# TensorE's code for an expert item: gate/up products grouped by parity, second parts behind them

**Profiler page.** One profiled execution on the slowest core, in us unless ns is written; L12 is line 12 of the kernel. 1 busy time (PEld: TensorE's weight loads), 2 busy tenths in 40 slices (PEclk: granted clock), 3 DMA queues, 4 the chain that ended last, 5 costly groups with the idle time before them and its releaser, 6 DMA issues.

```text
span 1292.7 us, 17645 instructions
## 1 busy us (share of the span) xinstructions
PE 1094.8 (85%) x6296; PEld 557.6 (43%) x6297; DVE 349.0 (27%) x841; ACT 186.1 (14%) x376; POOL 4.6 (0%) x13
## 2 busy tenths in 40 slices
PE   7999978899977769678899997899999877766685
PEld 5676543344432334233577653444444333332232
DVE  0764650111111111112366453112012111111113
ACT  3233310000010000001323330011001000001000
POOL 0000000000000000000000000000000000000000
PEclk9999998899998889889899998899999988888888
DMA  9914399899999999999931534177999999999995
GB/s 374 390 66 177 130 425 426 365 417 426 427 426 430 427 428 427 428 400 421 419 158 66 194 130 199 74 317 315 426 404 429 428 428 427 428 428 427 428 402 221
DMA packets 37032, 444.65 MB, mean 344 GB/s; under 512 B 4352, under 2 KB 4608, under 8 KB 6144
## 3 DMA queue, kind: packets, MB, share of 16 engines
q1 hardware_dynamic: 35840, 439.91, 81.4%
q0 software_dynamic: 1152, 4.19, 0.8%
HBM read 443.04 MB, written 1.05 MB: 344 GB/s over the span
## 4 chain that ended last, share of the span: by engine, by line
PE 58%; DMA 36%; issue 4%; DVE 2%; ACT 0%; DVEq 0%; SPq 0%
DMA ring<-in_w_down_dram 36%; PE lo L613 13%; PE lo L625 10%; PE acc L524 9%; PE acc L502 5%; PE lo L600 5%; PE lo L732 3%; PE acc L588 3%; PE acc L690 2%; PE lo L588 1%; PE acc L566 1%; PE lo L554 1%; PE acc L486 1%; PE lo L790 1%; PE lo L543 1%
## 5 line engine op out<-in xcount | busy, mean ns | idle before, releaser
L625 PE MATMUL lo<-ring,work 128*32 128x512 f32 x2096 | 265.1, 652 | 135.0 <-DMA ring<-in_w_down_dram 118.4
L613 PE MATMUL lo<-ring,work 128*64 128x512 f32 x800 | 184.2, 617 | 27.8 <-issue 22.8
L625 PEld LDWEIGHTS lo<-ring,work 128*32 128x32 f32 x2096 | 71.2, 116 | 306.5 <-issue 169.8
L600 PEld LDWEIGHTS lo<-work,h 128*128 128x128 f32 x1152 | 144.2, 201 | 71.3 <-issue 65.0
L600 PE MATMUL lo<-work,h 128*128 128x128 f32 x1152 | 162.6, 292 | 3.6 <-DVE work L1357 1.9
L613 PEld LDWEIGHTS lo<-ring,work 128*64 128x64 f32 x800 | 59.4, 142 | 147.5 <-issue 142.9
L524 PE MATMUL acc<-ring 128*128 128x256 f32 x512 | 120.9, 392 | 0.0
L524 PEld LDWEIGHTS acc<-ring 128*128 128x128 f32 x512 | 99.6, 197 | 20.5 <-issue 7.4
L1072 ACT ACTIVATE work<-lo 64x512 f32<-64x512 f32 x24 | 14.2, 593 | 487.6 <-PE lo L625 487.6
L1436 DVE COPY work<-lo 128x512 f32<-128x512 f32 x24 | 16.6, 692 | 219.2 <-PE lo L625 219.2
L690 PE MATMUL acc<-work 64*128 64x512 f32 x264 | 65.6, 615 | 0.0
(11 more groups left out here) (195 smaller groups left out, 712.0 us busy)
## 6 DMA issues: line engine op xcount, KB each, us to landing
ring<-in_w_gate_dram SPq DMA_DIRECT2D x64, 2048.0 KB, 17.8
ring<-in_w_up_dram SPq DMA_DIRECT2D x64, 2048.0 KB, 24.6
ring<-in_w_down_dram SPq DMA_DIRECT2D x48, 2048.0 KB, 23.5
ring<-in_w_in_dram SPq DMA_DIRECT2D x24, 1024.0 KB, 26.1
work<-in_w_down_dram SPq DMA_DIRECT2D x16, 1024.0 KB, 25.5
ln_gb<-in_w_down_dram SPq DMA_DIRECT2D x16, 1024.0 KB, 27.5
ring<-in_w_out_dram SPq DMA_DIRECT2D x8, 1024.0 KB, 28.8
ln_gb<-in_ln_dram POOLq DMA_DIRECT2D x8, 512.0 KB, 11.4
```

The costliest lines, as they stand in the source:

```text
L600: mm = nc.tensor.matmul(lo[:, 2 + k // 4, (k % 4) * P:(k % 4 + 1) * P], h[:, t, k * P:(k + 1) * P], place_t[:, t], start=(k % 4 == 0 and t ...
L613: mm = nc.tensor.matmul(lo[half * W:(half + 1) * W, bank, :], lhsT, slot[:, at:at + 512], start=start, stop=stop, skip_group_check=True)
L625: return nc.tensor.matmul(lo[at * T:(at + 1) * T, bank, :], lhsT, slot[:, col:col + 512], start=start, stop=stop, skip_group_check=True)
```

**Timings so far.**

| what | value |
|---|---|
| median of 3 runs | 1293.19 us (1289.43 to 1295.51) |
| span of the profiled execution | 1292.7 us |
| TensorE matmuls | 1094.8 us busy (85%) |
| TensorE weight loads (overlap them) | 557.6 us (43%) |
| VectorE, ScalarE | 349.0 us (27%), 186.1 us (14%) |
| bytes read from HBM | 443.04 MB, 344 GB/s over the span |
| queue q8, instructions | 26 packets, 0.43 MB |
| chain that ended last | TensorE 58%, DMA 36%, "issue" 4% |

**Reference program.**

```python
def expert_block(args):
    xblk, e = args
    a = jax.nn.silu(xblk @ w_gate[e]) * (xblk @ w_up[e])
    return a @ w_down[e]
yb = lax.map(expert_block, (xb, blk_e)).reshape(rows, D)
out = jnp.zeros((T + 1, D)).at[row_tok].add(yb * row_gate[:, None])[:T]
```

**Patch.** The branches of an item are arranged in another order. Before, the kind of item is asked first, and its two first parts (even, odd) and its second part stand together. After, parity is asked first: the three even first parts stand behind the head of the loop, then the three odd ones, and then, behind a second set of tests on the kind, the wide, the tiny and the narrow second part. The products themselves, their waits and their signals are the same.

```diff
@@ -928,29 +928,33 @@
                     odd_up_full = pe.snap(l * (16 * (HALF_TURNS - 1)) + expert * 8 + 8)
                     downs = (odd, full, pe.snap(l * (32 * (HALF_TURNS - 1)) + expert * 16 + 32), odd_full)
                     pe.wait_ge(xg_ready, turn)
-                    with pe.If(kind < TINY_KINDS):
-                        with pe.If(odd < 1):
+                    with pe.If(odd < 1):
+                        with pe.If(kind < TINY_KINDS):
                             tiny_gate_up(EVEN, UP, even_full, even_full)
                         with pe.Else():
-                            tiny_gate_up(ODD, ODD_UP, odd_full, odd_up_full)
-                        tiny_item(downs, g, turn)
-                    with pe.Else():
-                        with pe.If(kind < NARROW_KINDS):
-                            with pe.If(odd < 1):
+                            with pe.If(kind < NARROW_KINDS):
                                 narrow_matrix(0, 0, EVEN, even_full)
                                 narrow_matrix(1, 1, UP, even_full)
                             with pe.Else():
+                                wide_matrix(0, 0, EVEN, even_full)
+                                wide_matrix(1, 2, UP, even_full)
+                    with pe.Else():
+                        with pe.If(kind < TINY_KINDS):
+                            tiny_gate_up(ODD, ODD_UP, odd_full, odd_up_full)
+                        with pe.Else():
+                            with pe.If(kind < NARROW_KINDS):
                                 narrow_matrix(0, 0, ODD, odd_full)
                                 narrow_matrix(1, 1, ODD_UP, odd_up_full)
-                            narrow_item(downs, g, turn)
-                        with pe.Else():
-                            with pe.If(odd < 1):
-                                wide_matrix(0, 0, EVEN, even_full)
-                                wide_matrix(1, 2, UP, even_full)
                             with pe.Else():
                                 wide_matrix(0, 0, ODD, odd_full)
                                 wide_matrix(1, 2, ODD_UP, odd_up_full)
-                            wide_item(downs, g, turn)
+                    with pe.If(kind > NARROW_KINDS - 1):
+                        wide_item(downs, g, turn)
+                    with pe.Else():
+                        with pe.If(kind < TINY_KINDS):
+                            tiny_item(downs, g, turn)
+                        with pe.Else():
+                            narrow_item(downs, g, turn)
                     pe.wait_ge(plan_ready, l + 2)
                     pe.sem_inc(passed, 1)
```

**Estimate beforehand.** Late in a loop the weight stream (428 GB/s) sets the time; early, TensorE's late slot freeing does. Layer 1 at -5 to +3 us and layer 2 at -6 to +5 sum to about -3: 1290 us, range 1280 to 1301.

**After the run.** Run time stayed within half a per cent, up by 0.46%.

The changed kernel took 1297.92 us (median of 5 runs, 1296.13 to 1300.75) against 1293.19 us before: ratio 1.0046, 95% interval 1.0027 to 1.0066. It is slower by about 4.7 us. The profiled executions span 1299.1 and 1292.7 us, 6.4 us apart.

What follows compares the result with a forecast made beforehand.

Steps and rivals of the forecast that it cites:

- what kind of wait it is: TensorE's waits on issue in both layer loops: code fetched at first use, once per layer, roughly 3.3 us for each piece.
- the sum for layer 1: Layer 1's stream changes by -5 to +3 us: 6.14 us wait lost, first item's far jump to its second part added.
- The lost wait: Layer 1, ahead of the first even narrow item: its 6.14 us wait goes, its code lying shortly behind the head.
- the term: Each layer's first item jumps beyond the odd block: one to three pieces, 3.3 to 10 us, less 1 to 2 us.
- the reading: Layer 1, 200 to 260 us: the stream moves 394 GB/s instead of 428, a loss of about 4.8 us.
- the first wait: Layer 2, 7.79 us ahead of an even narrow item: about one or two pieces of it go, 3.3 to 6.6 us.
- The way to slower: Jumps to second parts and between tests cost two more pieces per layer: 13 us, 1306 us; slower by over 0.5%: 0.21.

**Why the prediction was wrong.**

**The main cause, in short.** TensorE waits when it jumps for the first time in a layer to code that lies far from what it has read. The change makes these waits 23.6 us in place of 12.8 in layer 1, chiefly by putting the tiny and the narrow second part far behind (9.68 and 7.88 us, where there was none), and 5.7 in place of 11.3 in layer 2. Layer 1's loop becomes 12.2 us longer and layer 2's 5.3 us shorter; the kernel takes 1297.92 us instead of 1293.19. With the wide second part alone moved from between the first parts and the other second parts to the end, the changed kernel takes 1285.02 us, against 1292.23 us of the kernel before on that chip (0.9925, interval 0.9898 to 0.9952).

**Right: what kind of wait it is.** The prediction read the waits on "issue" as code fetched at its first use in a layer, paid once. That is shown: 64 matmul calls that never run, put between the tiny first parts and the tiny second part of the kernel before, made it 1.0124 times as long (1.0088 to 1.0161), while two more executed tests in each item changed nothing (1.0007, 0.9993 to 1.002). The instruction queue's packets show it too; q8 is taken for TensorE's queue, as its packets are 26 before, 28 after and 33 with the calls that never run, while those of q14 stay 14. The changed kernel from 178 to 250 us (queue: packets, MB, share of 16 engines), while layer 1's first three items run:

```profile
q8 instruction: 9, 0.15, 0.8%
q14 instruction: 1, 0.01, 0.0%
```

From 250 to 600 us, in all other items of that layer, q8 has no packet and the answer holds these queues alone:

```profile
q1 hardware_dynamic: 11099, 149.08, 100.5%
q14 instruction: 1, 0.01, 0.0%
```

The Trainium skill, "Runtime: NRT & Kernel Launch", section "Instruction fetch mechanics", says that instructions come in blocks of 16 KiB and that a taken branch to a block outside the current window of two forces a fetch before execution goes on. The trace agrees on the size: 0.43 MB in 26 packets before are 16 to 17 KB each. The waits stand behind jumps. The same section has an instruction memory of two such blocks and no cache, but gives TensorE 128 KiB, eight blocks. For TensorE the measurement decides against a window of two: 9 packets were fetched from 178 to 250 us and none in the 350 us after it, while the items went on to jump between even and odd, tiny and narrow code. It leaves room for the eight: by an estimate from the calls in the program and the section's 256 instructions to a block, the loop's code is some 5 to 6 blocks. As 9 packets came in the first three items, some blocks came more than once or code behind the loop was read too; which of the two isn't recorded.

**Wrong: the sum for layer 1.** The prediction gave layer 1 -5 to +3 us: the wait of 6.14 us ahead of the first even narrow item is lost, and the layer's first item jumps far to its second part, for 3.3 to 10 us less the 1 to 2 us that it waits anyway. Measured: +12.2. The lost wait was right. The first item's new one was 9.68 us, where it had waited 1.78 us for VectorE, and lies at the upper end of the term. The failed step is that only the first item was charged. It is tiny, and its second part isn't that of the second item, a narrow one, which paid 7.88 us for the narrow second part, farthest of all, behind the wide and the tiny one. The prediction put this at nothing. With the wait ahead of the odd narrow item nearly as before (6.07 us against 6.62), the sum of waits rose by 10.9 us. With the second parts alone moved, both new waits were there (8.94 and 7.43 us), layer 1's loop was 7.6 us longer than before and layer 2's 4.2 us shorter, and the kernel ran at 1.0013 (1.0000 to 1.0026) of before. Of the 12.2 us some 1.6 are the loop's first gather, during which the granted clock was 0.66 instead of 1.00.

**What a lost microsecond costs in layer 1.** The prediction read that the weight stream lost 4.8 us there beside 12.8 us of waits, which would price a microsecond of waiting below one. Its range for layer 1 charged each in full all the same, and the runs bear out the range, not the reading. TensorE's own work and waits are the chain up to the point where a transfer of weights takes over, at 363.55 us before and 375.89 us after:

```profile
363.55 23.15 DMA ring<-in_w_down_dram
```

```profile
375.89 24.40 DMA ring<-in_w_down_dram
```

The new waits fell in the stretch in which slots must be given back, and the stream ran short. Windows (stretch, length, busy us by engine, PEclk, DMA share, GB/s) of the kernel before:

```profile
160.00:200.00 40.00, 29.04 (x196) 15.40 (x196) 18.38 (x61) 4.93 (x7) 0.00 (x0) 0.88 1.01 425
200.00:240.00 40.00, 33.45 (x156) 13.46 (x154) 4.28 (x9) 2.46 (x3) 0.00 (x0) 0.87 0.94 397
240.00:280.00 40.00, 39.25 (x203) 16.58 (x199) 4.97 (x10) 3.06 (x4) 0.00 (x0) 1.00 0.97 397
```

And of the changed one:

```profile
160.00:200.00 40.00, 26.73 (x176) 16.26 (x175) 17.35 (x57) 5.55 (x8) 0.00 (x0) 0.83 0.99 410
200.00:240.00 40.00, 25.71 (x122) 12.46 (x120) 4.28 (x9) 2.31 (x3) 0.00 (x0) 0.83 0.80 321
240.00:280.00 40.00, 39.42 (x206) 17.14 (x202) 6.68 (x15) 2.62 (x4) 0.00 (x0) 1.00 0.84 349
```

The stream moved 40 x (425 + 397 + 397 - 410 - 321 - 349) GB/s x us = 5.6 MB less in these 120 us, which at 428 GB/s is 13.0 us, against 12.2 us that the loop became longer. From 280 to 360 us it moves 427 to 428 GB/s in both kernels, from 363.55 and 375.89 us on it sets the time, and nothing gives the loss back.

**Layer 2: inside the range, at its edge, with a term left out.** Forecast -6 to +5 us, measured -5.3. Right was that the first even narrow item, now behind the head of the loop, loses its wait (7.79 us, of which 1.5 remain as the ordinary wait for ScalarE), and that the jump to the second part costs, 5.74 us for the narrow one. But the prediction took the tiny item that waited 3.54 us for an odd one. It is even, so its code too came to lie behind the head and that wait went, which the sum did not have. With a gain of 3.3 to 6.6 us for the first wait alone and the measured cost of the jump, layer 2 would have been about level; that it came out near the lower end is in part luck.

**The way to slower.** The prediction's rival was that jumps to the second parts and between their tests cost two visible pieces more in each layer, 6.6 us a layer and 13 us in all, 1306 us. Its kind of wait is what happened, in other sizes: ahead of second parts the changed kernel waits 17.6 us in layer 1 and 5.7 us in layer 2, and the waits that went take most of this back. The total moved +4.7 us where -3 was forecast: the time lies within the stated range, on the other side.

**What stays open.** Which block each packet held isn't recorded. So it isn't shown why the grouping by parity makes the odd narrow item wait 6.07 us, and 2.35 with a short one of 0.84 without it, nor why this wait rose to 8.72 us when only the wide second part behind it was moved. The number of packets doesn't give the price: with the wide part last there are 28 too, at 1285.02 us. Code was moved only by whole parts or by about one block, so the distance of a part and where it begins in a block are not told apart. Nor was it tried whether the waits in layer 1 are longer than in layer 2 because the weight stream is busy while the code is fetched.

**What to carry to other kernels.**

In a loop whose body is several times what has been read ahead, lay out the code in the order in which the first few items run it, with rarely run kinds behind everything else: moving one seldom used part (run once in 34 items) took the changed kernel from 1297.92 us (1.0046 of the kernel before) to 1285.02 us (0.9925). Count a first jump to far code for each kind that the first items use, not once for the first item. Such a wait is dear at the start of a phase, where the engine gives back the buffers that a saturated stream needs: in layer 1, 10.9 us more of it went with a loop 12.2 us longer.

**What the runs showed of the hardware that I had not expected.**

Code that lies idle isn't free: 64 matmul calls that never run, put between two parts that do, cost 16.9 us (1309.09 against 1292.23). And a wait for code also costs behind it: after the wait of 9.68 us the granted clock was 0.50, the lower of TensorE's two levels (1.2 GHz), and the 12 gather matmuls took 2.93 us, where after a wait of 3.10 us, with the wide part last, they took 1.71. The clock fell there too, only later: it was 0.66 from 185 to 190 us. Windows of the changed kernel:

```profile
182.00:191.00 9.00, 0.00 (x0) 0.00 (x0) 0.68 (x1) 0.38 (x1) 0.00 (x0) 0.74 1.00 418
191.00:196.00 5.00, 4.55 (x21) 4.11 (x22) 0.42 (x1) 0.37 (x1) 0.00 (x0) 0.50 1.02 433
196.00:204.00 8.00, 8.00 (x59) 3.76 (x58) 2.08 (x3) 1.28 (x1) 0.00 (x0) 0.97 0.85 322
```

The Trainium skill, "TensorE: Matmul & The Clock Gate", Part 1, says that the array's clock is gated by how busy TensorE has been; the rows agree: idle from 182 to 191 us (0.74 in the mean), half clock until 196, then 0.97.
